# Last mixer of a four-mixer network: one gate unit in another PSUM bank, small copies on ScalarE, weight splits and output columns in another order

**Profile.** One profiled execution on the slowest core, in us unless ns is written; L12 is line 12 of the kernel. 1 busy time (PEld: TensorE's weight loads), 2 busy tenths in 40 slices (PEclk: granted clock), 3 DMA queues, 4 the chain that ended last, 5 costly groups with the idle time before them and its releaser, 6 DMA issues.

```text
span 964.2 us, 16056 instructions
## 1 busy us (share of the span) xinstructions
PE 937.2 (97%) x5864; PEld 814.9 (85%) x5864; DVE 666.1 (69%) x1123; ACT 530.8 (55%) x935; POOL 72.0 (7%) x99
## 2 busy tenths in 40 slices
PE   6999999999999999999999999999999999999997
PEld 5999888888888976888888889888999889988885
DVE  4978666555455897575555477986779967498874
ACT  6554465444444776555444456655545753367773
POOL 0100011111100000100000000000020007111100
PEclk9999999999999999999999999999999999999999
DMA  8565557656665432666646553443223675322212
GB/s 297 172 197 173 188 176 233 217 181 221 199 206 173 147 99 87 255 205 202 208 161 209 174 198 105 157 132 109 78 77 109 198 246 189 126 71 90 89 32 101
DMA packets 42811, 156.39 MB, mean 162 GB/s; under 512 B 4956, under 2 KB 5228, under 8 KB 42112
## 3 DMA queue, kind: packets, MB, share of 16 engines
q1 hardware_dynamic: 40320, 146.02, 46.1%
q0 software_dynamic: 1856, 8.51, 2.5%
q10 hardware_dynamic: 576, 1.05, 0.3%
HBM read 154.51 MB, written 1.05 MB: 161 GB/s over the span
## 4 chain that ended last, share of the span: by engine, by line
PE 84%; DVE 9%; DMA 3%; ACT 3%; issue 1%; ACTq 0%; SPq 0%; DVEq 0%
PE ps L720 8%; PE ps L724 8%; PE ps L722 8%; PE ps L499 7%; PE ps L552 7%; PE ps L556 7%; PE ps L554 7%; PE ps L500 7%; PE ps L501 7%; DVE wl L1634 3%; DMA raw<-stream_dram 2%; PE ps L1070 1%; PE ps L1024 1%; PE ps L735 1%; DMA x0T<-xT_dram 1%; PE ps L813 1%
## 5 line engine op out<-in xcount | busy, mean ns | idle before, releaser
L1634 DVE TENSOR_TENSOR wl<-raw,wh 128x1024 fp32r<-128x1024 f32 x272 | 333.3, 1242 | 118.5 <-ACT wh L1157 63.2
L1157 ACT ACTIVATE wh<-raw 128x1024 fp32r<-128x1024 f32 x176 | 183.8, 1056 | 102.8 <-DMA raw<-stream_dram 77.2
L499 PE MATMUL ps<-hxa,wh 128*128 128x256 f32 x672 | 197.1, 293 | 13.1 <-DVE hxa L1645 8.5
L500 PE MATMUL ps<-hxa,wh 128*128 128x256 f32 x672 | 190.7, 284 | 0.0
L501 PE MATMUL ps<-hxa,wl 128*128 128x256 f32 x672 | 190.5, 284 | 0.0
L499 PEld LDWEIGHTS ps<-hxa,wh 128*128 128x128 f32 x672 | 129.2, 192 | 24.1 <-issue 15.3
L720 PE MATMUL ps<-wh,hxa 128*128 128x512 f32 x352 | 139.1, 395 | 0.9 <-DVE hxa L1655 0.9
L724 PE MATMUL ps<-wl,hxa 128*128 128x512 f32 x352 | 137.3, 390 | 0.0
L722 PE MATMUL ps<-wh,hxa 128*128 128x512 f32 x352 | 137.0, 389 | 0.0
L500 PEld LDWEIGHTS ps<-hxa,wh 128*128 128x128 f32 x672 | 129.4, 193 | 0.1
L501 PEld LDWEIGHTS ps<-hxa,wl 128*128 128x128 f32 x672 | 129.3, 192 | 0.0
(11 more groups left out here) (368 smaller groups left out, 1293.6 us busy)
## 6 DMA issues: line engine op xcount, KB each, us to landing
raw<-stream_dram SPq DMA_DIRECT2D x272, 512.0 KB, 4.1
biasm<-bias_dram POOLq DMA_DIRECT2D x12, 192.0 KB, 4.5
w<-w_dram POOLq DMA_DIRECT2D x1, 2048.0 KB, 10.0
mlw<-mlw_dram POOLq DMA_DIRECT2D x1, 1056.0 KB, 6.2
x0T<-xT_dram ACTq DMA_DIRECT2D x4, 256.0 KB, 7.2
x<-x_dram SPq DMA_DIRECT2D x1, 1024.0 KB, 7.6
mem<-memT_dram SPq DMA_DIRECT2D x1, 1024.0 KB, 7.1
grow<-rows_dram POOLq DMA_DIRECT2D x2, 512.0 KB, 4.1
```

The costliest lines, as they stand in the source:

```text
L499: pe.matmul(o, wh[:, w_s, w_cols], act[hi], start=start, stop=False, skip_group_check=True)
L500: pe.matmul(o, wh[:, w_s, w_cols], act[lo], start=False, stop=False, skip_group_check=True)
L1157: act.activation(wh[:, v % RING, :], raw[:, v % RAW, :], ACT.Copy).then_inc(wh_ready, 1)
L1634: dve.tensor_tensor(wl[:, s % RING, :], raw[:, s % RAW, :], wh[:, s % RING, :].bitcast(F32), ALU.subtract).then_inc(wl_ready, 1)
```

**Starting point.**

| | us |
|---|---|
| median of the timed runs | 964.7 |
| profiled execution: its own time | 965.92 |
| profiled execution: span | 964.2 |
| TensorE matmul busy (937.2), share of the span | 97% |
| VectorE busy, share | 666.1, 69% |
| ScalarE busy, share | 530.8, 55% |
| granted TensorE clock, mean | 0.998 |
| VectorE `wl` split of one unit (L1634, x272), mean | 1.242 |

**Task.**

```python
def nsa_mixer(h, w_in, b_gate, cmp_pe, cmp_w1, cmp_w2, w_out, cos, sin):
    q, k_c, v_c, k_s, v_s, k_w, v_w, z, g_logit = jnp.split(h @ w_in, np.cumsum(sizes).tolist(), axis=-1)
    ...
    k_cmp = compress(k_c, cmp_pe[0], cmp_w1[0], cmp_w2[0])
    v_cmp = compress(v_c, cmp_pe[1], cmp_w1[1], cmp_w2[1])
    ...
    # o_cmp, o_sel, o_win: compressed, selected and window attention, each (B, S, heads, 64)
    o = gate[..., 0:1] * heads(o_cmp) + gate[..., 1:2] * heads(o_sel) + gate[..., 2:3] * heads(o_win)
    return (o.reshape(B, S, NSA_INNER) * jax.nn.silu(z)) @ w_out

x = x + nsa_mixer(rmsnorm_2(x, nsa_norm[j]), ...)
return rmsnorm_2(x, final_norm)
```

**Change tried.** Five things, all behind the projections of the last mixer:

- Gate unit 0 is projected into bank 6 (the values' bank) instead of bank 7. The rotation of pair 1 waits only for the query unit in bank 7.
- The four copies of the compressed values from PSUM bank 4 into `vx` (15 rows x 128 columns each) are done by ScalarE behind the exponentials of pair 0, no longer by VectorE; the first transposes, which overwrite the bank, wait for them.
- VectorE's splits: pair 0 makes one instead of two, pairs 1 and 2 make two each (one of them left from the pair before, ahead of the gate's eviction), pair 3 makes three (two of them ahead of the gate's eviction).
- Around the last pairs the splits stand ahead of the high and low parts of the attention output that they followed.
- Output: for the second token half the units' first column halves come first, then all second column halves. The third addition, the first gain multiplication and the first sum stand ahead of the last addition; the last scaling and the last two stores are cut at column 640, not 512.

```diff
--- before.py
+++ after.py
@@ -134,7 +134,7 @@
            + [("z", c) for c in range(Z_LATE)], _ml_bank)
 PM_OUT = _plan([("out", c) for c in range(ML_CH)], [])
 PN = _plan(N_PRE, lambda e: N_BANKS[N_PRE.index(e)])
-PN.update(_plan(_flat(N_FILL), [7]))
+PN.update(_plan(_flat(N_FILL), lambda e: 6 if e == ("z", 0) else 7))
 PN_OUT = _plan(OUT_ORDER, [])
 UNITS = _units
 
@@ -479,7 +479,7 @@
                 load(u, u)
 
             for p in range(4):
-                o = slice(p % 2 * 512, p % 2 * 512 + 512)
+                o = (slice(0, 512), slice(512, D), slice(0, 640), slice(640, D))[p]
                 if p < 3:
                     sp.wait_ge(out_ready, p + 1)
                 else:
@@ -1095,33 +1095,40 @@
 
             def n_output_tokens(a):
 
-                for t in range(2):
+                def part(t, k, half):
+
+                    s = PN_OUT["out", k] % RING
                     tok = slice(t * P, t * P + P)
-                    for k in range(a, KC):
-                        s = PN_OUT["out", k] % RING
-                        if t == 0:
-                            pe.wait_ge(y_ready, Y_N + k + 1)
-                            weights(PN_OUT["out", k])
-                        for half in range(2):
-                            o = ps[:, 2 * t + half, :]
-                            wc = slice(512 * half, 512 * half + 512)
-                            pe.matmul(o, y[:, k, 0, tok], wh[:, s, wc], start=False, stop=False, skip_group_check=True)
-                            pe.matmul(o, y[:, k, 1, tok], wh[:, s, wc], start=False, stop=False, skip_group_check=True)
-                            mm = pe.matmul(o, y[:, k, 0, tok], wl[:, s, wc], start=False, stop=(k == KC - 1),
-                                           skip_group_check=True)
-                            if k == KC - 1 and (t, half) != (1, 1):
-
-                                mm.then_inc(acc_done, 1)
-                        if t == 1:
-                            mm.then_inc(unit_done, 1)
+                    o = ps[:, 2 * t + half, :]
+                    wc = slice(512 * half, 512 * half + 512)
+                    pe.matmul(o, y[:, k, 0, tok], wh[:, s, wc], start=False, stop=False, skip_group_check=True)
+                    pe.matmul(o, y[:, k, 1, tok], wh[:, s, wc], start=False, stop=False, skip_group_check=True)
+                    mm = pe.matmul(o, y[:, k, 0, tok], wl[:, s, wc], start=False, stop=(k == KC - 1),
+                                   skip_group_check=True)
+                    if k == KC - 1 and (t, half) != (1, 1):
+
+                        mm.then_inc(acc_done, 1)
+                    return mm
+
+                for k in range(a, KC):
+                    pe.wait_ge(y_ready, Y_N + k + 1)
+                    weights(PN_OUT["out", k])
+                    for half in range(2):
+                        part(0, k, half)
+                for k in range(a, KC):
+                    part(1, k, 0)
+                for k in range(a, KC):
+                    part(1, k, 1).then_inc(unit_done, 1)
 
             for p in range(N_PAIRS):
                 if p < N_PAIRS - 1:
                     if p >= 1:
 
-                        pe.wait_ge(proj_taken, PN[N_FILL[p - 1][-1]].n + 1)
+                        pe.wait_ge(proj_taken, PN[N_FILL[p - 1][0 if p == 1 else -1]].n + 1)
                     rope_turn(5 + p, 7, T)
                 n_scores(p)
+                if p == 1:
+                    pe.wait_ge(cmp_ready, 2)
                 if p >= 1:
                     n_turn(2 * p - 2)
                 if p < N_PAIRS - 1:
@@ -1582,6 +1589,15 @@
                 if p == N_PAIRS - 1:
                     n_window(2 * p)
                 n_exps(2 * p + 1)
+                if p == 0:
+                    act.wait_ge(cmp_sum, 2)
+                    act.wait_ge(n_zeroed, 1)
+                    for g in range(2):
+                        for st in range(2):
+                            r = slice(HD * g + 32 * st, HD * g + 32 * st + NCMP)
+                            e = act.activation(vx[r, :, g, st, :],
+                                               ps[r, 4, HD:3 * HD].rearrange("p (k d) -> p k d", k=2), ACT.Copy)
+                    e.then_inc(cmp_ready, 1)
                 if 2 <= p < N_PAIRS - 1:
                     n_high(p - 2)
                 for e in N_FILL[p][1:2]:
@@ -1596,14 +1612,13 @@
                     if e[0] == "z":
                         act.wait_ge(proj_taken, PN[e].n + 1)
                         act.activation(n_e[:, e[1] % 2, :], zs[:, e[1], :], ACT.Tanh, scale=0.5).then_inc(z_tanh, 1)
+            ahead(PN["z", 6].u)
             n_high(N_PAIRS - 2)
-            ahead(PN["z", 6].u)
             n_copy(2 * N_PAIRS - 1)
             ahead(PN["z", 7].u)
             ahead(PN_OUT["out", 0])
-            ahead(PN_OUT["out", 1])
             n_high(N_PAIRS - 1)
-            for k in range(2, KC):
+            for k in range(1, KC):
                 ahead(PN_OUT["out", k])
             root_table()
             act.wait_ge(x_ready, 4 * 5 + 2)
@@ -1621,7 +1636,7 @@
                            scale=1.0 / D).then_inc(std2_ready, 1)
             act.wait_ge(rt2_ready, Q_FINAL2 + 2)
             act.wait_ge(xo_made, 2)
-            act.activation(xo[:, 512:D], xo[:, 512:D], ACT.Copy, scale=rt2[:, Q_FINAL2, 1:2]).then_inc(last_ready, 1)
+            act.activation(xo[:, 640:D], xo[:, 640:D], ACT.Copy, scale=rt2[:, Q_FINAL2, 1:2]).then_inc(last_ready, 1)
 
 
         @block.vector
@@ -2300,39 +2315,34 @@
                     take_n(e)
                 if p >= 2:
                     n_gate(p - 2)
-                if p == 0:
-                    dve.wait_ge(cmp_sum, 2)
-                    dve.wait_ge(n_zeroed, 1)
-                    for g in range(2):
-                        for st in range(2):
-                            r = slice(HD * g + 32 * st, HD * g + 32 * st + NCMP)
-                            e = dve.tensor_copy(vx[r, :, g, st, :],
-                                                ps[r, 4, HD:3 * HD].rearrange("p (k d) -> p k d", k=2))
-                    e.then_inc(cmp_ready, 1)
                 n_probs(2 * p)
                 n_cmp_probs(p)
                 if p == 0:
                     take_n(N_FILL[0][1])
                     n_probs(1)
-                    for e in N_FILL[0]:
-                        ahead(PN[e].u)
+                    ahead(PN["q", 2].u)
+                elif p < 3:
+                    ahead(PN["z", p - 1].u)
+                    take_n(N_FILL[p][1])
+                    n_probs(2 * p + 1)
+                    ahead(PN["q", p + 2].u)
                 else:
-                    for e in N_FILL[p][0:1]:
-                        ahead(PN[e].u)
-                    for e in N_FILL[p][1:2]:
-                        take_n(e)
+                    if p == 3:
+                        ahead(PN["z", 2].u)
+                    ahead(PN["q", p + 2].u)
+                    take_n(N_FILL[p][1])
                     n_probs(2 * p + 1)
-                    for e in N_FILL[p][1:2]:
-                        ahead(PN[e].u)
+                    ahead(PN["z", p].u)
                 if p >= 2:
                     low_part(n_y[:], p - 2, Y_N + p - 2)
             n_gate(N_PAIRS - 2)
+            ahead(PN["z", 6].u)
             low_part(n_y[:], N_PAIRS - 2, Y_N + N_PAIRS - 2)
-            ahead(PN["z", 6].u)
             ahead(PN["z", 7].u)
             n_gate(N_PAIRS - 1)
+            ahead(PN_OUT["out", 0])
             low_part(n_y[:], N_PAIRS - 1, Y_N + N_PAIRS - 1)
-            for k in range(KC - 1):
+            for k in range(1, KC - 1):
                 ahead(PN_OUT["out", k])
             dve.wait_ge(grow2_landed, 16)
 
@@ -2359,18 +2369,17 @@
                 o = slice(512 * half, 512 * half + 512)
                 dve.scalar_tensor_tensor(out=x[:, 0, o], in0=x[:, 0, o], scalar=rt2[:, Q_FINAL2, 0:1], in1=grow2[:, o],
                                          op0=ALU.mult, op1=ALU.mult).then_inc(out_ready, 1)
-            add(2)
-            add(3)
-            dve.wait_ge(ssq_ready, 2 * Q_FINAL2 + 2)
-            dve.tensor_scalar(ms[:, 1:2], ms[:, 0:1], 1.0 / D, EPS2, ALU.mult, ALU.add).then_inc(half_ready, 1)
-
             for half in range(2):
                 o = slice(512 * half, 512 * half + 512)
+                add(2 + half)
                 dve.wait_ge(x_ready, 4 * 5 + 3 + half)
                 dve.tensor_tensor(xo[:, o], x[:, 1, o], grow2[:, o], ALU.mult).then_inc(xo_made, 1)
+                if half == 0:
+                    dve.wait_ge(ssq_ready, 2 * Q_FINAL2 + 2)
+                    dve.tensor_scalar(ms[:, 1:2], ms[:, 0:1], 1.0 / D, EPS2, ALU.mult, ALU.add).then_inc(half_ready, 1)
             invert_token(1)
-            dve.wait_ge(xo_made, 1)
-            dve.tensor_scalar(xo[:, 0:512], xo[:, 0:512], rt2[:, Q_FINAL2, 1:2], None, ALU.mult).then_inc(out_ready, 1)
+            dve.wait_ge(xo_made, 2)
```

(1 more changed line is left out.)

**Estimate beforehand.** TensorE, 97% busy, bounds the kernel, with gaps to win only at the last mixer's ends: 1.5 - 0.25 + 0.6 + 0.4 = 2.25 us, taken as 2.4 us. Predicted 962.3 us, range 961.0 to 964.3.

**After the run.** Change in run time: -0.32%.

The changed kernel took 962.18 us (median of 7 runs, 961.3 to 962.88), the kernel before in the same comparison 964.7 us: ratio 0.9968, 95% interval 0.9959 to 0.9978, so 2.1 to 4.0 us less. The profiled execution of the changed kernel took 962.78 us, with a span of 961.1 us; the granted clock is 1.00 in both kernels in every stretch of the last mixer from pair 0 up to the last matmul.

A forecast was written before the change was run, and what follows sets the result against it.

The forecast's parts named there:

- four terms: Last mixer's two ends: 1.5 us won in pairs 0 and 1, 0.25 lost at pair 3, 0.6 output stage, 0.4 tail.
- The first term: Pairs 0 and 1: own bank and VectorE's relief end TensorE's waits, 1.9 us less 0.4 us charged, so 1.5 us won.
- This charge: Pair 0: copies behind ScalarE's exponentials, ahead of a split and the windows, hold the first transposes; 0.4 us lost.
- all gaps together: TensorE: gaps between matmuls slightly larger than the idle time shown, so 2.4 us taken instead of 2.25 us.
- Pair 3: Deferred split, 1.24 us, ahead of the gate's eviction against about 1.0 us of VectorE idle; some 0.25 us given back.
- The forecast rival: Pairs 3 to 6: VectorE doesn't catch up, each loses about 1 us, some 966.5 us; chance of slower 0.06.
- The output stage: TensorE's wait for the last low part: its load starts over 2 us earlier, 0.6 us won.
- The tail: After the last matmul: about 0.25 us from a gain multiplication and about 0.15 us from the last scaling, 0.4 us won.
- the longer lead of the third addition: Tail: brings nothing, since the last addition still follows the last matmul.
- the shorter last scaling: Tail, ScalarE: 0.72 us for 512 columns shrinks with 384 by about 0.15 us.

**Why the prediction was right, and which of its terms were off.**

The change was forecast to make the kernel some 2.4 us faster, to 962.3 us; it took 962.18 us. The direction, the places and roughly the size came out. Of the four terms two were too small and two too large.

**The main cause.** In the pairs and the output stage TensorE had bubbles only at both ends. At the start it waited for evictions by VectorE (0.98, 0.52 and 0.42 us), and there 2.19 of the 3.3 us were won. Two things held it at once: query and gate unit shared one PSUM bank, and VectorE had a chain without a gap of over 0.35 us from the first maxima of pair 0 to the eviction of pair 1's query unit. With only gate unit 0 moved to bank 6, 0.31 us were won in this stretch. With only VectorE's relief (the four small copies on ScalarE, one split left from pair 0 to pair 3) it was 0.73 us, with both 2.19 us. Without the bank VectorE has room but waits for TensorE (1.02 us); without the relief TensorE has a bank but waits for VectorE's rotation product (1.53 us). Another 0.86 us were won in the output stage, where the weight splits now stand ahead of a wait, and 0.31 us behind the last matmul.

**The first term, too small: 1.5 us forecast for pairs 0 and 1, 2.19 us measured.** It added three shown waits (1.9 us) and took off 0.4 us, since the small copies, now on ScalarE ahead of a split and the windows, would hold the first transposes. This charge was the wrong step. With the copies put back on VectorE the transposes came only 0.22 us earlier, and pair 1's gate unit 0.74 us later. The 0.22 us were off the path: in the changed kernel TensorE still waited 0.15 us for VectorE's eviction ahead of that gate unit, so earlier transposes would only have made this wait longer. Of the 1.92 us of shown waits 1.77 us went. The other 0.42 us stand in no shown idle time.

A wait costs more than its shown idle time. The one of the output stage shows by how much: with the splits of the end put back, a wait was shown as 0.68 us and the stretch was 0.93 us longer (19.09 against 18.16). 0.16 us of the difference is that the matmul ahead of the wait is shown with 0.39 us though the next could start after 0.23 us, and 0.08 us that the second matmul behind the wait starts 0.31 us after the first, not 0.23. (By the Trainium skill, "Perfetto Trace Analysis", section "Identifying the Most-Contended Engine", matmul busy time is no good measure, because matmuls are pipelined; the traces here agree: 97% busy in both kernels, and 3.3 us apart.) The prediction named this and allowed 0.15 us for all gaps together, where it was 0.42 us in the pairs and 0.24 us in the output stage.

**Pair 3, too large: 0.25 us forecast to be given back, 0.11 us measured.** The split left out of pair 0 is made up in pair 3, ahead of the gate unit's eviction. VectorE's wait for scores, 1.00 us per pair, took nearly all of its 1.22 us. From the rotation of pair 2 to that of pair 4 it took 23.92 us with the deferral, and 23.81 us with the splits in their old places. The forecast rival, VectorE falling behind for good (966.5 us), did not happen: its wait of 1.01 us was back one pair later.

**The output stage, too small: 0.6 us forecast, 0.86 us measured.** The mechanism was right. The low part of output unit 4, whose raw buffer the last load needs, stood behind a 2.43 us wait for ScalarE's high part; ahead of it, it starts 2.85 us earlier (2.40 against 5.25 us behind the values of pair 7), and TensorE's wait for the last low part is gone. With the old order of the splits, and everything else changed, the stretch took 19.09 us, about as before (19.02). The size was off by 0.24 us, the part of a wait of 0.62 us that the idle time doesn't show. (The last load, of 512 KB, took 3.3 us before and 3.4 us after, so it landed earlier by nearly all that it started earlier. The fit of the Trainium skill, "DMA: Bandwidth & Descriptors", section "Anatomy of one DMA", for transfers issued from GpSimd, 2.0 us plus bytes over 436 GB/s, would give an estimate of 3.2 us; this load is issued from SyncE, and the traces' number counts.)

**The tail, too large: 0.4 us forecast, 0.31 us measured.** The longer lead of the third addition was to bring nothing; no run changed it alone. Taking one gain multiplication out of the reciprocal's way was to bring 0.25 us, and that was right: the reciprocal starts 2.23 us after the last matmul's start instead of 2.49. Wrong was the 0.15 us for the shorter last scaling. ScalarE's part did shrink from 0.72 to 0.61 us, but it is not on the path: with the cut put back at 512 the queue of stores is still busy with the first of its two issues when ScalarE ends. The end then came 6.55 us after the last matmul's start, against 6.50 to 6.51 us in four kernels with the cut at 640. By these traces the cut is worth 0.04 us, through the smaller last store (192 KB, landing 2.7 us after its issue, against 256 KB and 2.8 us).

**What was luck.** By the traces the four terms make 3.3 us, not 2.4. The median of the runs moved 2.5 us, with an interval of 2.1 to 4.0 us. The part of the program ahead of the change varied by 2.9 us over eight traces, far more than the 0.8 us between the two. That the forecast time came within 0.2 us of the median is luck; its terms are further from the stretches.

**What to carry to other kernels.**

When an engine waits several times in a row for the same other engine, the waits can be one shortage, not several. Here a bank of its own for the gate unit only moved 1.5 us of waiting to the next hand-over; together with 2.4 us less work on the late engine it was won. A low-priority piece of work, such as a split that is made several units ahead, can be deferred to a stretch in which the same engine waits anyway; look there for the idle time that it must fit into. For parts far below one per cent measure between two marks of the same engine, inside the trace, not by spans.

**What the runs showed of the hardware.**

- Four copies of 15 x 128 from PSUM took 1.18 us on VectorE and 1.09 us on ScalarE, some 0.3 us for one, so the move cost ScalarE no more than it spared VectorE.
- A wait of TensorE shown as 0.68 us made the stretch 0.93 us longer, one shown as 0.62 us 0.86 us.
- A product of 128 x 4 values on VectorE took 0.17 us behind the small copies and 0.72 us behind the query's eviction (changed kernel). The reason is open.
- Of the last two stores of a token half, issued back to back from SyncE, the second is issued 0.38 us after the first and lands 2.8 us after its own issue with 256 KB, 2.7 us with 192 KB.
- Stretches of the same code repeat to 0.01 to 0.02 us on TensorE (20.93, 20.93 and 20.94 us in three kernels), while the point at which the stretch begins varied by 2.9 us.
